# Folded squares, respread casts, bounded gathers and chunk-wise first tiles in an eight-core hybrid decoder layer

## Chip, cores and metric

The kernel runs on the 8 cores of one Trainium2 chip. The metric is the device time of the slowest core, in microseconds (us). Times from the profile are those of one profiled execution, taken on its slowest core (core 6).

## What is computed

One decoder layer over two sequences of 8192 tokens with 1024 features. Inputs and outputs are float32. The layer is three sub-layers, each between two RMS norms and with a residual add:

```python
x = x + 0.5 * rms_norm(swiglu(rms_norm(x, ffn1_pre_g), ffn1_w_gu, ffn1_w_down), ffn1_post_g)
y = hybrid_mixer(rms_norm(x, mix_pre_g), w_in, conv_w, ..., w_o)
x = x + rms_norm(y, mix_post_g)
x = x + 0.5 * rms_norm(swiglu(rms_norm(x, ffn2_pre_g), ffn2_w_gu, ffn2_w_down), ffn2_post_g)
```

`swiglu` has 2816 hidden features. The mixer is half a gated linear recurrence (a convolution of width 4, two block-diagonal gates, a scan along the sequence) and half attention with 8 heads over a window of 128 tokens; both halves are normed and multiplied with `w_o`.

## The kernel before, in words

**Tiles.** A tile is 512 tokens, with its features on the partitions: 8 chunks of 128 features. Each core makes 18 passes of a feed-forward layer (FFN), `s` = 0 to 17. Passes 0 to 12 are the first FFN of a tile each (some cores have empty tiles ahead, so that the recurrence starts warm), and the last ones are the second FFN; which weights passes 13 to 15 use depends on the core, so GpSimd picks them by an indirect gather (`picked_load`). Mixer work rides on the passes: the recurrence of tile `z` in pass `z+1`, attention of the five tiles a core owns in passes 11, 12, 13, 15, 16 (`i` = 0 to 4), and the projections with `w_o` in passes 12 to 16.

**A pass** is 22 tiles `gu` (gate and up: 8 + 8 matmuls of 128x512 each, L634 and L640) and 8 tiles `down` (22 matmuls each, L664). Passes 0 and 1 run as a pair on the same weights. For a gate ScalarE makes the tanh (L803), and VectorE two products (L1036, L1042); a PSUM bank of gates is free again after its first product. `down` is drained by ScalarE: a copy (L812) and a square (L824).

**Norms.** An RMS norm needs the sum of squares over all features, that is over partitions. ScalarE squares 8 chunks (`sq`, L863), VectorE adds them in pairs (`sa`, L1054, 128x1024 at a time), and TensorE adds the rest over the partitions with a matrix of ones: `fin` (L681), 4 matmuls for 8 chunks, 8 where there is no `sa` (tiles 0 and 1). Then ScalarE makes the reciprocal root (L876, L879) and VectorE the normed chunks (`nr`, L1110): `hnf` for an FFN, `hnm` for the mixer. The post-norm of an FFN sums squares in `sqy`: `ya` (L1047) adds pairs, `sum_y` (L652) multiplies by the ones, 4 or 5 times a pass, in bank 7; `yend` is the last of them and `yn` the root. The norm after `w_o` does the same with `oa` and `sum_o` (L774) for i < 3, and with `sa o` and `fin` for i = 3 and 4. `yr` and `or` (L1069, L1073, L1219, L1223) scale and add the residual.

**Order.** Each engine issues in a fixed order, made by `schedule()`: a pass has 31 positions, gu tiles at 0 to 21, down tiles at 22 to 29, and everything else has a position in the table `PLACES`. An engine takes its own pieces in that order and waits where a piece is not ready.

**Weights.** They stream through a ring of 5 slots (`ring`). SyncE loads them from bfloat16 copies in HBM; a load is issued when the tile five uses earlier is done. In the pair of passes 0 and 1 GpSimd casts the float32 weights on load (L1265) and SyncE stores the copies back (L1404). The other weights are cast HBM to HBM by GpSimd in 56 pieces (`cast_plan`, at 6 positions a pass: 0, 4, 8, 21, 25, 29), and behind the same GpSimd queue stand `hg` (gathers of normed tiles, L1339, L1341), `hl`, `zg` (the gather of a residual tile, L1372) and `xcopy`: 24 copies of 256 KB of inputs into `z_save`, three a pass in passes 2 to 9, so that one gather can find them. `hg(0)` stands at position 0.129 of pass 10 and waits for the last gu tile of that pass.

**Start.** SyncE loads tiles 0 and 1 in halves (`xload_half`). GpSimd waits for the first half, casts weight 0 in, waits for the second, and casts weights 1 to 4 in. The order then has: norm of tile 0, `gu(0,0)`, the norm sums of tile 1, `gu(0,1)`, `gu(1,0)`. The first gu tile of a pass waits chunk by chunk for `hnf` in its gate, then does its up.

Of the kernel before, what the change touches and what calls it, by code (L numbers as in the profile page):

```python
# [18 lines left out]
NT = 512  # L19
# [22 lines left out]
        "sq f": [-1.064, -1.009, -0.579, -0.377, .053, .548, .557, .787], "fin f": [.913], "nr f": [.189, .264,  # L42
        .293, .417], "sq f 2": [37.691, 38.076, 39.479, 40.174, 42.098, 44.425, 45.416, 45.631], "fin f 2":
        [50.143], "nr f 2": [45.586, 47.438, 49.002, 58.563], "xload": [-5.259, 7.42, 8.069, 8.42, 22.375, 39.878,
        44.456, 46.704], "yn": [60.056, 60.274], "sa f 2": [39.868, 43.723], "ya 0": [45.426, 48.029, 48.172,
        58.573], "ya 1": [45.239, 47.525, 56.023, 60.411]},
    2: {
        "yr 0": [-0.924, -0.558, -0.361, .117, .148, 2.194, 2.393, 4.573], "sq mx 0": [1.579, 3.15, 3.951, 4.634,
# [1581 lines left out]
```

## Time and profile before

| what | value |
|---|---|
| median of 3 runs | 2599.03 us (2596.27 to 2600.65) |
| the profiled execution | 2601.06 us, span 2599.5 us |
| spans of the 8 cores | 2586.2 to 2599.5 us |
| TensorE busy | 2493.7 us (96%), 11884 matmuls |
| VectorE busy | 1606.2 us (62%) |
| ScalarE busy | 1445.8 us (56%) |
| granted TensorE clock, mean of core 6 | 0.987 |
| HBM | 454.72 MB read, 93.06 MB written, 211 GB/s |

The span runs from the first to the last instruction of a core; the difference of 1.56 us to the execution's time lies around it. The granted clock is a share of 2.4 GHz: 1.00 is 2.4 GHz and 0.50 is 1.2 GHz. Matmuls overlap, so that the mean of one is longer than its share of the time.

### The profile page before, as it was taken

How to read it: one execution, taken by the hardware profiler on the slowest of the kernel's cores; microseconds unless marked ns; L12 is line 12 of the kernel's file. 1: busy time of each engine (PE TensorE's matmuls, PEld its weight loads, DVE VectorE, ACT ScalarE, POOL GpSimd, SP SyncE). 2: the span in 40 equal slices, each digit the busy share in tenths (PEclk: the TensorE clock that was granted, in tenths of full speed). 3: DMA queues.
4: the chain of work that ended last, by engine and by line, in shares of the span. 5: the costliest groups of instructions: out<-in, count | busy, mean ns of one | idle time of the engine just before them, and what ended most of it. 6: DMA issues, size and time to landing. Idle time of an engine off the chain costs nothing.

```text
span 2599.5 us, 41414 instructions; the slowest of 8 cores (2586.2 to 2599.5 us)
## 1 busy us (share of the span) xinstructions
PE 2493.7 (96%) x11884; PEld 1128.5 (43%) x11884; DVE 1606.2 (62%) x2626; ACT 1445.8 (56%) x2423; POOL 216.9 (8%) x262
## 2 busy tenths in 40 slices
PE   6999999999999999999999999999999999799797
PEld 2444444444444444444444444444444444344243
DVE  4431877565656565656564776777875767577352
ACT  3122595646463737373736586785774758567421
POOL 1110000000000000000001000001222323000000
PEclk9999999999999999999999999999999999899898
DMA  9976677676868676767867676555557665365444
GB/s 204 172 160 146 154 181 187 179 192 174 207 171 214 174 213 174 218 183 229 206 209 200 202 198 193 184 182 183 192 164 240 208 200 185 120 211 158 134 157 135
DMA packets 177243, 480.47 MB, mean 185 GB/s; under 512 B 27712, under 2 KB 36032, under 8 KB 173568
## 3 DMA queue, kind: packets, MB, share of 16 engines
q1 hardware_dynamic: 135072, 356.67, 43.7%
q0 software_dynamic: 41952, 121.16, 22.5%
q8 instruction: 104, 1.70, 0.3%
q14 instruction: 115, 0.94, 0.1%
HBM read 454.72 MB, written 93.06 MB: 211 GB/s over the span
## 4 chain that ended last, share of the span: by engine, by line
PE 86%; DMA 4%; DVE 4%; ACT 3%; issue 3%; DVEq 0%; ACTq 0%; SPq 0%; POOLq 0%
PE ps L634 25%; PE ps L640 24%; PE ps L664 23%; PE ps L620 9%; DMA s_ring<-bd 2%; PE ps L681 1%; DMA s_ring<-bgu 1%; PE ps L696 1%; PE ps L744 1%; DVE s_hnf L1110 1%; PE ps L652 1%; PE ps L754 1%; DVE s_hnm L1110 0%; DVE s_y L1069 0%; DMA s_X<-xs 0%
## 5 line engine op out<-in xcount | busy, mean ns | idle before, releaser
L634 PE MATMUL ps<-s_hnf,s_ring 128*128 128x512 bf16 x3168 | 758.9, 381 | 26.9 <-DVE s_hnf L1110 15.6
L640 PE MATMUL ps<-s_hnf,s_ring 128*128 128x512 bf16 x3168 | 752.4, 381 | 0.0
L664 PE MATMUL ps<-s_act,s_ring 128*128 128x512 bf16 x2992 | 660.3, 379 | 11.2 <-DMA s_ring<-bd 9.6
L803 ACT ACTIVATE s_sg<-ps 128x512 f32<-128x512 f32 x396 | 235.3, 594 | 480.1 <-PE ps L634 477.2
L634 PEld LDWEIGHTS ps<-s_hnf,s_ring 128*128 128x128 bf16 x3168 | 306.9, 98 | 408.5 <-issue 53.3
L1036 DVE SCALAR_TENSOR_TENSOR s_sg<-s_sg,ps 128x512 f32<-128x512 f32 x396 | 270.9, 684 | 331.2 <-ACT s_sg L803 329.6
L640 PEld LDWEIGHTS ps<-s_hnf,s_ring 128*128 128x128 bf16 x3168 | 311.1, 98 | 377.3 <-issue 7.0
L664 PEld LDWEIGHTS ps<-s_act,s_ring 128*128 128x128 bf16 x2992 | 291.0, 98 | 365.2 <-issue 18.8
L1042 DVE TENSOR_TENSOR s_act<-ps,s_sg 128x512 bf16<-128x512 f32 x374 | 258.6, 692 | 74.8 <-PE ps L640 50.2
L620 PE MATMUL ps<-s_hnm,s_ring 128*128 128x512 bf16 x832 | 194.0, 382 | 5.3 <-DVE s_hnm L1110 5.0
L863 ACT ACTIVATE s_sqn<-s_X 128x512 bf16<-128x512 f32 x252 | 151.4, 624 | 65.0 <-DVE s_X L1073 42.9
L812 ACT ACTIVATE s_y<-ps 128x512 f32<-128x512 f32 x136 | 80.1, 589 | 162.5 <-PE ps L664 162.4
L1110 DVE SCALAR_TENSOR_TENSOR s_hnf<-s_X,s_vec,s_rs_n 128x512 bf16<-128x512 f32 x136 | 93.4, 745 | 92.0 <-ACT s_rs_n L879 91.7
L620 PEld LDWEIGHTS ps<-s_hnm,s_ring 128*128 128x128 bf16 x832 | 80.8, 98 | 105.3 <-issue 11.9
L1069 DVE SCALAR_TENSOR_TENSOR s_y<-s_y,s_gh,s_rs_y 128x512 f32<-128x512 f32 x136 | 99.8, 744 | 35.9 <-ACT s_rs_y L840 35.9
L885 ACT ACTIVATE s_xl<-ps 128x512 f32<-128x512 f32 x64 | 37.9, 595 | 132.1 <-DVE s_xl L1117 90.3
L803 ACT ACT_TABLE_LOAD x68 | 87.2, 1283 | 31.5 <-PE ps L634 30.6
L1054 DVE TENSOR_TENSOR s_sqn<-s_sqn 128x1024 bf16<-128x1024 bf16 x78 | 53.6, 687 | 82.0 <-ACT s_sqn L863 49.9
L1125 DVE SCALAR_TENSOR_TENSOR s_xc<-s_xl,s_vec,s_xc 128x512 f32<-128x512 f32 x128 | 96.0, 750 | 10.6 <-DVE s_xc L1125 0.5
L1110 DVE SCALAR_TENSOR_TENSOR s_hnm<-s_X,s_vec,s_rs_n 128x512 bf16<-128x512 f32 x120 | 83.4, 744 | 28.0 <-ACT s_rs_n L879 27.1
L1047 DVE TENSOR_TENSOR s_sqy<-s_sqy 128x512 bf16<-128x512 bf16 x68 | 28.5, 422 | 116.5 <-ACT s_sqy L824 116.3
L1278 POOL DMA_INDIRECT s_ring<-bgu,s_table x66 | 66.7, 1011 | 259.8 <-PE ps L640 155.3
(169 smaller groups left out, 2292.4 us busy)
## 6 DMA issues: line engine op xcount, KB each, us to landing
s_ring<-bgu SPq DMA_DIRECT2D x286, 512.0 KB, 4.7
s_ring<-bd SPq DMA_DIRECT2D x208, 352.0 KB, 3.5
s_ring<-bwin SPq DMA_DIRECT2D x114, 256.0 KB, 3.6
s_X<-xs SPq DMA_DIRECT2D x80, 256.0 KB, 3.9
z_save<-s_X SPq DMA_DIRECT2D x32, 512.0 KB, 5.1
s_ring<-wgu POOLq DMA_DIRECT2D x22, 512.0 KB
bgu<-s_ring SPq DMA_DIRECT2D x22, 512.0 KB, 8.2
bgu<-wgu POOLq DMA_DIRECT2D x22, 512.0 KB, 9.6
```

Source lines behind the costliest of these rows:

```text
L620: ins = pe.matmul(bank[:, 0:rhs.shape[2]], lhsT=slot(key)[:, kk * 128:(kk + 1) * 128], rhs=rhs[:, kk, :], start=(kk == 0), stop=(kk == 7))
L634: ins = pe.matmul(bg[:], lhsT=w[:, kk * 256:kk * 256 + 128], rhs=hnf[s % 2][:, kk, :], start=(kk == 0), stop=(kk == 7))
L640: ins = pe.matmul(bu[:], lhsT=w[:, kk * 256 + 128:kk * 256 + 256], rhs=hnf[s % 2][:, kk, :], start=(kk == 0), stop=(kk == 7))
L664: ins = pe.matmul(bank[:], lhsT=w[:, kk % HJ * 128:(kk % HJ + 1) * 128], rhs=act_of(s, kk), start=(kk == 0), stop=(kk == NJ - 1))
L803: ac.activation(out=sg[n % 2][:], in_=ps[2 * (n % 2)][:], func=AF.Tanh, scale=0.5).then_inc(*S["sig"](s, j))
L812: ac.activation(out=y_of(s, m), in_=bank[:], func=AF.Copy)
L863: ac.activation(out=square_of(kind, t, m), in_=src, func=AF.Square).then_inc(*S["osq"](kind, t, m))
L1036: ve.scalar_tensor_tensor(out=sg[n][:], in0=sg[n][:], scalar=1.0, in1=ps[2 * n][:], op0=ALU.add, op1=ALU.mult).then_inc(*S["gmul"](s, j))
L1042: ve.tensor_tensor(out=act_of(s, j), in0=ps[2 * n + 1][:], in1=sg[n][:], op=ALU.mult).then_inc(*S["act"](s, j))
L1069: ve.scalar_tensor_tensor(out=yt, in0=yt, scalar=gh[:, g + n:g + n + 1], in1=(rs_o if s == 1 else rs_y)[:], op0=ALU.mult, op1=ALU.mult).th ...
L1110: ve.scalar_tensor_tensor(out=dst, in0=src, scalar=vec[:, col + kk:col + kk + 1], in1=rs_of(kind)[:], op0=ALU.mult, op1=ALU.mult).then_inc ...
L1125: ve.scalar_tensor_tensor(out=x_c[:], in0=xl[:, c, kk:kk + NT], scalar=cw(c, kk), in1=x_c[:], op0=ALU.mult, op1=ALU.add).then_inc(*S["cv"] ...
```

## The change

- **Folded squares.** In passes 2 to 13 (`y_folded`) VectorE folds the four pairs of squares of the post-norm into one pair, by three adds of 128x1024, and `yend` does both remaining matmuls. `oa` and `sum_o` do the same for i < 3. `sa` folds eight squares by three adds instead of two, so that `fin` has 2 matmuls instead of 4. The norms `f 16`, `f 17`, `o 3` and `o 4` get no adds at all and 8 matmuls.
- **Chunk-wise first tiles** (`gu_by_chunk`). In passes 0 and 1 the first tile does gate and up of each chunk as it comes; in passes 16 and 17 the first two tiles do.
- **Casts respread.** The 56 pieces are placed by `PLACES`, 7 in pass 2, 5 in each of passes 3 to 11, 4 in pass 12; the signal is split for gu and down weights; the 4 pieces for `lp` move from pass 0 to the end of the pair.
- **Bounded gathers.** `xcopy` goes; `zg(0..2)` gathers from the input and then, having waited for it, from `z_save`, and on each core the rows of one of the two are out of bounds and skipped.
- **Start.** Weights 0 and 1 are cast in without a wait, the others behind tile 1's second half; tile 1's load waits for tile 0's first half; the loads are cut at 1024 elements; the norm sums and most of the norm of tile 1 stand ahead of `gu(0,0)`.
- `PLACES` is new throughout; the waits for `ident` move to its first use.

```diff
 def y_terms(s):
-    return ([(0, 2), (2, 4), (4, 6), (6, 8)] if s < 2 else [(0, 3), (2, 5), (4, 7), (6, 8)] if s < 14 else
+    return ([(0, 2), (2, 4), (4, 6), (6, 8)] if s < 2 else [(0, 8), (1, 8)] if y_folded(s) else
             [(0, 3), (2, 5), (4, 7), (6, 7), (7, 8)])
...
 def alone(kind, t):
-    return (kind, t) in (("f", 0), ("f", 1))
+    return (kind, t) in (("f", 0), ("f", 1), ("f", 16), ("f", 17), ("o", 3), ("o", 4))
...
+CAST_FIRST = {2: 0} | {s: 7 + 5 * (s - 3) for s in range(3, 13)} | {13: 56}
+CASTS = {s: cast_chunks()[CAST_FIRST[s]:CAST_FIRST[s + 1]] for s in range(2, 13)}
...
+            def gu_by_chunk(s, tiles):
+                for j in tiles:
+                    pe.wait_ge(*loaded(("gu", s, j)))
+                    if gate_before(s, j):
+                        pe.wait_ge(*gate_before(s, j))
+                    if up_before(s, j):
+                        pe.wait_ge(*up_before(s, j))
+                for kk in range(8):
+                    pe.wait_ge(*S["hn"]["f", s, kk])
+                    for j in tiles:
+                        w, pair = slot(("gu", s, j)), gu_turn[s, j] % 2
+                        gate = pe.matmul(ps[2 * pair][:], lhsT=w[:, kk * 256:kk * 256 + 128], ...)
+                        up = pe.matmul(ps[2 * pair + 1][:], lhsT=w[:, kk * 256 + 128:kk * 256 + 256], ...)
...
             def sa(kind, t, h):
-                ve.tensor_tensor(out=sqn[:, 4 * h:4 * h + 2, :], in0=sqn[:, 4 * h:4 * h + 2, :],
-                                 in1=sqn[:, 2:4, :], op=ALU.add).then_inc(*S["sqa"](kind, t, h))
+                more = 4 if h == 1 else 2
+                ve.tensor_tensor(out=sqn[:, 0:2, :], in0=sqn[:, 0:2, :], in1=sqn[:, more:more + 2, :],
+                                 op=ALU.add).then_inc(*S["sqa"](kind, t, h))
...
+                if i < 3:
+                    po.indirect_dma_start(out=xt, out_offset=None, in_=xs_rows, ...,
+                                          bounds_check=16 * 128 - 1, oob_is_err=False).then_inc(*S["g_x"](i))
+                    po.wait_ge(*S["g_x"][i])
...
-            def xcopy(n, m):
-                po.dma_start(out=z_save[128 * n:128 * (n + 1), cols], in_=xs[13 + n][:, cols]).then_inc(*S["xcp"](n, m))
```

The places that the prediction speaks of, before and after:

```
pass 0:     fin f (tile 1)  .913 -> -2.59       nr f  .189, .264, .293, .417 -> -21.033, -2.949, -0.331, .14
pass 2:     cast                -> 9.372 ... 26.918 ; the 4 pieces for lp: 59.324, 59.839, 63.56, 64.59 of the pair
pass 3-10:  cast  0, 4, 8, 21, 25, 29 -> -0.407, 2.172, 6.1, 9.1, 26.848     hg(0) .129 -> 6.193
            ya  24.219, 25.443, 28.694, 30.694 -> 24.788, 27.469, 29.264     yend .129 -> .684
pass 15:    sq f  28.743 ... 30.18 -> 29.191 ... 29.845 (down 7 is at 29)    nr f  30.346 ... -> 30.317 ...
pass 16:    yr  -0.982, -0.733, -0.708, -0.676, ... -> -1.318, -1.008, -0.776, -0.586, ...   fin mx  1.386 -> 1.547
pass 17:    yn  .01 -> .738
```

## Rows read from the trace of the kernel before

**Rows 1.** The page's list of busy time by engine.

```profile
PE 2493.7 (96%) x11884; PEld 1128.5 (43%) x11884; DVE 1606.2 (62%) x2626; ACT 1445.8 (56%) x2423; POOL 216.9 (8%) x262
```

**Rows 2.** Waits of TensorE, core 6: total us, times, longest us.

```profile
PE ps L681 <- DVE s_sqn L1054: 22.2, 7, 9.6
PE ps L634 <- DVE s_hnf L1110: 15.6, 10, 7.1
...
PE ps L664 <- DMA s_ring<-bd: 9.6, 8, 2.4
PE ps L634 <- DMA s_ring<-bgu: 6.9, 3, 3.0
```

**Rows 3.** TensorE by line: xcount, busy us, mean ns, idle before.

```profile
L681 PE MATMUL ps<-s_sqn,s_ones 128*128 128x512 bf16 x168 | 48.0, 398 | 33.9 <-DVE s_sqn L1054 22.2 <-ACT s_sqn L863 11.6
...
L652 PE MATMUL ps<-s_sqy,s_ones 128*128 128x512 bf16 x76 | 28.4, 382 | 7.9 <-ACT s_sqy L824 6.2 <-DVE s_sqy L1047 1.6
```

**Rows 4.** The chain that ended last, undisturbed down tiles of pass 17: start, us.

```profile
2542.25 18.99 PE ps L664 x88
```

**Rows 5.** Stretch by stretch: us, busy of each engine, clock, DMA share, GB/s.

```profile
1400.00:1450.00 50.00, 43.16 (x198) 18.74 (x196) 28.98 (x47) 23.65 (x40) 3.09 (x4) 0.97 0.86 219
```

**Rows 6.** Time line, start of the kernel: start, us, instruction, idle before.

```profile
9.16 0.74 POOL L1265 DMA_DIRECT2D s_ring<-wgu  x1 [6.86 <-DMA s_X<-xs]
...
17.25 5.39 DVE L1110 SCALAR_TENSOR_TENSOR s_hnf<-s_X,s_vec,s_rs_n 128x512 bf16<-128x512 f32 x8 [10.78 <-ACT s_rs_n L879]
22.60 4.61 SPq L1404 DMA_DIRECT2D bgu<-s_ring  x2
...
22.77 3.57 PE L634 MATMUL ps<-s_hnf,s_ring 128*128 128x512 bf16 x8 [7.13 <-DVE s_hnf L1110]
...
39.77 2.89 PE L640 MATMUL ps<-s_hnf,s_ring 128*128 128x512 bf16 x8
```

**Rows 7.** DMA queues between 14 and 22 us: packets, MB, share.

```profile
q1 hardware_dynamic: 319, 1.27, 51.4%
q0 software_dynamic: 316, 0.62, 50.8%
```

**Rows 8.** DMA issues between 1360 and 1450 us: size, us to landing.

```profile
bd<-wd POOLq DMA_DIRECT2D x5, 352.0 KB, 18.2
```

**Rows 9.** DMA issues between 900 and 1300 us.

```profile
s_ring<-bgu SPq DMA_DIRECT2D x73, 512.0 KB, 4.9
...
bd<-wd POOLq DMA_DIRECT2D x9, 352.0 KB, 8.0
```

**Rows 10.** Time line, pass 15 to 16, TensorE.

```profile
2260.53 5.22 PE L634 MATMUL ps<-s_hnf,s_ring 128*128 128x512 bf16 x8 [3.44 <-DVE s_hnf L1110]
2265.55 2.75 PE L640 MATMUL ps<-s_hnf,s_ring 128*128 128x512 bf16 x8
...
2273.57 0.59 PE L681 MATMUL ps<-s_sqn,s_ones 128*128 128x512 bf16 x2 [1.39 <-DVE s_sqn L1054]
```

**Rows 11.** Time line, pass 16 to 17: TensorE, then ScalarE.

```profile
2462.01 5.22 PE L634 MATMUL ps<-s_hnf,s_ring 128*128 128x512 bf16 x8 [2.90 <-DVE s_hnf L1110]
...
2476.47 1.89 PE L634 MATMUL ps<-s_hnf,s_ring 128*128 128x512 bf16 x8
...
2467.36 1.28 ACT L803 ACT_TABLE_LOAD   x1 [6.70 <-PE ps L634]
...
2473.29 0.60 ACT L803 ACTIVATE s_sg<-ps 128x512 f32<-128x512 f32 x1
```

**Rows 12.** VectorE by line and form.

```profile
L1054 DVE TENSOR_TENSOR s_sqn<-s_sqn 128x1024 bf16<-128x1024 bf16 x78 | 53.6, 687 | 82.0 <-ACT s_sqn L863 49.9 <-ACT s_sqn L1000 31.7 <-issue 0.3
...
L1047 DVE TENSOR_TENSOR s_sqy<-s_sqy 128x512 bf16<-128x512 bf16 x68 | 28.5, 422 | 116.5 <-ACT s_sqy L824 116.3
```

**Rows 13.** The residual gathers: ns min/median/max, first and last start; issue to landing.

```profile
L1372 POOL DMA_INDIRECT s_X<-z_save,s_table x5: 936/942/1294, 1671.7 to 2404.7; - x5
...
DMA to landing us min/median/max: 10.0/10.5/11.3
```

More of the change, by code:

```diff
@@ L41 @@
     0: {
[L42 to L46, printed above, removed]
@@ L173, with cast_chunks @@
     17: {
-        "yr": [1.8, 2.152, 8.44, 10.77, 16.05, 16.11, 18.59, 20.41], "zst": [11.172, 22.077, 24.082, 29.504],
-        "yend": [-0.22], "yn": [.01], "ya": [23.5, 24.325, 27.334]},
-}
+        "yr": [1.8, 2.152, 10.599, 11.445, 16.05, 18.59, 20.41, 31.633], "zst": [11.435, 12.73, 22.077, 29.504],
+        "yend": [-0.168], "yn": [.738], "ya": [22.389, 24.085, 31.643]},
+}
+def cast_chunks():
+    out = [("w_in", "win", n, 0, 1024) for n in range(4, 14)] + [("w_o", "wo", n, 0, 1024) for n in range(8)]
+    out += [("w_2g", "wgu2", j, 0, 2048) for j in range(NJ)]
+    return out + [("w_2d", "wd2", m, h * HJ * 128, HJ * 128) for m in range(8) for h in range(2)]
@@ L179, in att_pass @@
+CAST_FIRST = {2: 0} | {s: 7 + 5 * (s - 3) for s in range(3, 13)} | {13: 56}
+CASTS = {s: cast_chunks()[CAST_FIRST[s]:CAST_FIRST[s + 1]] for s in range(2, 13)}
+CASTS[0] = [("w_lru", "win", n, 0, 1024) for n in range(4)]
 def att_pass(i):
@@ L212, in norm_pieces @@
     if not alone(kind, t):
-        out["sa " + kind] = [("sa", kind, t, h) for h in range(n // 4)]
+        out["sa " + kind] = [("sa", kind, t, h) for h in range(3 if n == 8 else 1)]
     return out
@@ L243, in finish_pieces @@
     if i < 3:
-        out["oa"] = [("oa", i, m) for m in (0, 2, 4, 6)]
-    else:
-        out["sa o"] = [("sa", "o", i, h) for h in range(2)]
+        out["oa"] = [("oa", i, m) for m in (2, 4, 6)]
     return out
@@ L262, in pass_pieces @@
         out["xload"] = [("xload", s + 1, m) for m in range(8)]
-    if 2 <= s < 10:
-        out["xcopy"] = [("xcopy", n, s - 2) for n in range(3)]
+    if s in CASTS:
+        out["cast"] = [("cast", s, n) for n in range(len(CASTS[s]))]
     for i in range(NMIX):
@@ L343, in side_groups @@
     return out
-def cast_plan():
-    chunks = [("w_in", "win", n, 0, 1024) for n in range(4, 14)] + [("w_o", "wo", n, 0, 1024) for n in range(8)]
-    chunks += [("w_2", "wgu2", j, 0, 2048) for j in range(NJ)]
-    chunks += [("w_2", "wd2", m, h * HJ * 128, HJ * 128) for m in range(8) for h in range(2)]
-    plan = {(0, 4 + 4 * n): [("w_lru", "win", n, 0, 1024)] for n in range(4)}
-    slots = (0, 4, 8, 21, 25, 29)
-    for n, chunk in enumerate(chunks):
-        plan.setdefault((2 + n // 6, slots[n % 6]), []).append(chunk)
-    return plan
 class Signal:
@@ L421, in emit @@
     down_at = {n: p for p, n in down_turn.items()}
-    casts = cast_plan()
-    cast_total = {}
-    for chunks in casts.values():
-        for group, *_ in chunks:
-            cast_total[group] = cast_total.get(group, 0) + 1
+    cast_last = {chunk[0]: chunk[1:] for s in sorted(CASTS) for chunk in CASTS[s]}
+    pace, tile = {}, None
+    for p in order:
+        if p[0] in ("gu", "down"):
+            tile = p
+        elif p[0] == "cast":
+            pace[p[1:]] = tile
     with contextlib.ExitStack() as stack:
@@ L673, in yend @@
             def yend(s):
-                sum_y(s, y_terms(s)[-1][0])
+                for term, after in y_terms(s):
+                    if after == 8:
+                        sum_y(s, term)
             def fin(kind, t):
@@ L1274, in picked_load @@
                 po.wait_ge(*S["back%d" % (kept % NSLOT)][weights[kept][0]])
-                last = [c for where in sorted(casts) for c in casts[where] if c[0] == "w_2"][-1]
-                po.wait_ge(*S["w_2"][last[1:]])
+                group = "w_2g" if name[:3] == "wgu" else "w_2d"
+                po.wait_ge(*S[group][cast_last[group]])
                 both = bgu[index] if name[:3] == "wgu" else bd[index][col // (HJ * 128)]
@@ L1287, in position, with cast @@
                     picked_load(u)
-            def chunk(s, n):
-                for group, name, index, col, cols in casts.get((s, n), ()):
-                    po.wait_ge(*(S["gate"][s, n] if n < NJ else S["dhalf"][s, n - NJ]))
-                    po.dma_start(out=bf16_copy(name, index, col, cols), in_=given[name][index][:, col:col + cols],
-                                 max_dma_last_dim=4096).then_inc(*S[group](name, index, col, cols))
+            def cast(s, n):
+                group, name, index, col, cols = CASTS[s][n]
+                kind, t, at = pace[s, n]
+                po.wait_ge(*S["gate" if kind == "gu" else "dhalf"][t, at])
+                po.dma_start(out=bf16_copy(name, index, col, cols), in_=given[name][index][:, col:col + cols],
+                             max_dma_last_dim=4096).then_inc(*S[group](name, index, col, cols))
             def gu(s, j):
@@ L1297, in gu @@
                     position(stored(("gu", s, j)))
-                chunk(s, j)
             def down(s, m):
@@ L1388, in gpsimd @@
             does = {"gu": gu, "down": down, "lp": lp, "gp": gp, "q": q, "k": k_, "v": v, "op": op, "hg": hg, "hl": hl, "zg": zg,
-                    "xcopy": xcopy}
+                    "cast": cast}
             for p in order:
@@ L1416, in load @@
                 else:
-                    group = "w_lru" if key[0] == "lp" else "w_in" if name == "win" else "w_o" if name == "wo" else "w_" + name[-1]
-                    last = [c for where in sorted(casts) for c in casts[where] if c[0] == group][-1]
-                    sp.wait_ge(*S[group][last[1:]])
+                    group = ("w_lru" if key[0] == "lp" else "w_in" if name == "win" else "w_o" if name == "wo" else
+                             "w_2g" if name[:3] == "wgu" else "w_2d")
+                    sp.wait_ge(*S[group][cast_last[group]])
                 sp.dma_start(out=ring[u % NSLOT][:, 0:cols],
```

183 lines of the change are left out of this document (110 added, 73 removed), and 197 rows, old and new, of the table PLACES.

## Prediction

> **What bounds the kernel now.** I read the busy list first: TensorE is busy for 96% of the span, VectorE for 62% and ScalarE for 56% [rows 1]. So a matmul that goes away is time saved wherever TensorE does not wait, and work added to VectorE is free unless it is late at one place. Then the list of TensorE's waits, which shows where the other 105.8 us (2599.5 - 2493.7) are. 16.5 us (9.6 + 6.9) are waits for weights that had not landed; 37.8 us (22.2 + 15.6) are waits for norms, at the start and at the passes 15 to 16 and 16 to 17, where there is no other work to put between [rows 2]. 11.6 us more are the wait for the first squares [rows 3]. The rest, 39.9 us, is the tail after the last matmul and many small waits. Last the stretches: in 1400 to 1450 us TensorE was busy for 43.16 of 50 us with the DMA engines at 0.86, and the clock fell to 0.97 of 2.4 GHz on the mean, that is 0.03 x 50 = 1.5 us at the 1.2 GHz level, entered after these waits [rows 5].
>
> **Matmuls removed.** y sums: 12 passes x (4 - 2) = 24 of the 76 at L652. `fin`: 16 norms `mx` and 14 norms `f` (2 to 15) x (4 - 2) = 60 of L681 [rows 3]. `sum_o`: by the code 3 x (4 - 2) = 6 of 12. In all 90, in stretches where TensorE has other work. 16 are added (`f 16`, `f 17`, `o 3`, `o 4`, 4 each), in the two boundaries, costed there. One is worth 18.99 / 88 = 0.216 us, from 88 matmuls in a row [rows 4]: 90 x 0.216 = 19.4 us.
>
> **Adds.** An `sa` of 128x1024 takes 0.687 us, a `ya` of 128x512 0.422 us [rows 12]. 30 norms get one `sa` more (20.6 us), four lose both (-5.5), 12 passes and 3 `oa` groups go from 4 x 0.422 to 3 x 0.687 (+0.37 each, 5.6 us): VectorE does 20.7 us more in 2600, from 62 to 63%. What hides it is the gu and down tiles. The new dependency is that ScalarE may square `down` 4 and 6 only after the fold before them, instead of after a matmul; the bank of a down tile is free four tiles later, 14 us, so the fold has slack. If that cover were gone, each add would cost its 0.69 us. Bounds 0 and 20.7 us; I take 1.5, for VectorE is late in a few places only.
>
> **Ring waits.** The casts stand at six fixed positions, three in the down phase, where `xcopy` also moves; and `hg(0)` at position 0.129 of pass 10 waits for the last gu tile, with all casts of that pass behind it on GpSimd's queue. The trace shows the bunch: between 1360 and 1450 us five casts took 18.2 us to land [rows 8], where nine took 8.0 us between 900 and 1300 us [rows 9]. After, three of a pass's five casts stand ahead of `hg(0)`, four lie in the gu phase some 10 us apart, and the 24 copies are gone (6.3 MB read and as much written). Bound from above: all 16.5 + 1.5 = 18.0 us; from below 0, if other transfers hold the loads. I take 13, nearer to the upper, for the casts are what stands out in the rows. This also is what separates core 6 from the fastest core (2586.2): 13.3 us.
>
> **Start.** Before: the chunks of tile 0 were made from 17.25 to 22.64, and weight 0, issued at 9.16, landed at 22.6, as the store that waits for it shows; TensorE began at 22.77 and ended its third gu tile, with the up of `gu(1,0)` from 39.77, at 42.66 [rows 6]. So the weight was as late as the last chunk. It shared the engines with the X loads: 316 packets of the cast and 319 of the X loads moved in the same 8 us, with 0.62 and 1.27 MB [rows 7].
>
> The Trainium skill (DMA: Bandwidth & Descriptors, section SWDGE vs HWDGE vs iDMA) says that an engine takes turns between the software and the hardware queue. By that rule the two weights now issued first take turns from tile 0, which speaks against this part; the packets above do take turns, so it is in the term below already, and the sum by rule and by row is one.
>
> After: GpSimd's two casts cost 2 x 256 packets, tile 0 and 1 twice the packets of half the size. Both engines' shares in [rows 7] give 8 x 16 x 0.508 / 316 = 0.206 us for a packet of the cast and 8 x 16 x 0.514 / 319 = 0.206 us for one of X, of 4 KB on the mean (1.27 MB / 319). Tiles 0 and 1 are 4.2 MB, 1024 packets: (1024 + 512) x 0.206 / 16 = 19.8 us of all engines, with some 4 us before they run full and a reserve of 2: tile 1 has landed at about 25.7. Its last squares and sums take 2.7 more, and they now stand ahead of `gu(0,0)`: TensorE starts at 28.4, later than 22.77, but then has three tiles without a wait. The gate at 22.77 took 3.57 us for 8 matmuls, 0.427 each, the 1.2 GHz level; at the later restart in [rows 10] 8 and half of the next 8 ran so (5.22 us, paced by chunks, then 2.75), 12 in all. So 12 x 0.427 + 36 x 0.216 = 12.9, and the third tile ends at 41.3 + 0.16 (the modelled end): gain 1.2, bounds -2 and +4.
>
> **Pass 15 to 16.** The chain is `fin o`, 16 products and adds of `or`, squares of tile 16, `fin f`, `nr f`, and TensorE at 2260.53 [rows 10]. Without `sa` the root after `w_o` comes 0.6 earlier and `or` ends another 0.6 earlier; two of VectorE's products of `yr` move behind the first chunks (1.3) and `sa` is gone (0.4): in sum TensorE starts 2.9 earlier, at 2257.6. The clock is at 1.2 GHz there, as before, and 32 matmuls run dense: 12 x 0.427 + 20 x 0.216 = 9.4 us, done at 2267.0. But the next thing is `fin mx`, which waited until 2273.57 before [rows 10]: it needs the last `yr`, behind the products of `gu(16,0)`, whose gate is now complete only at 2266.3, against 2265.55 before. Table load 1.28, tanh 0.60 [rows 11], two products and an add at 0.7 each, a square 0.6, `sa` 0.69 and the signals between: 2272.1. Gain 1.4; bounds -1 and 5.
>
> **Pass 16 to 17.** The same: 0.5 (8 matmuls after `w_o` instead of 4 and a wait) + 0.6 + 1.4 from the two `sa` = 2.5 earlier, TensorE at 2459.5 instead of 2462.01. The dense run ends at 2468.9, not at 2473.0. What is late next is ScalarE: gate 0 is complete at 2468.2, where before its table load began at 2467.36 [rows 11]. Behind it come the tanh, two changes of table for `yn`, and the second tanh, which ended 6.5 us after that start (2473.29 + 0.60 - 2467.36). Its gate bank is then free at 2475.5, and the fourth gu tile, which began at 2476.47, cannot start earlier. Gain 1.0 of the 4.1 that the chunk-wise tiles promise; bounds -2 and 4.
>
> **Gathers.** The second gather waits for the first on GpSimd. A real one lands after 10.0 to 11.3 us [rows 13], and the picked weight loads of passes 13 and 14 stand behind it on the cores that take inputs there. The ring looks four tiles ahead, 4 x 16 x 0.216 = 13.8 us, and a load takes 4.9 [rows 9], so 8.9 of 10.5 us are hidden, twice. An empty gather is nowhere in the trace: at least its issue, 0.94 us, at most a full one, 10.5 [rows 13]. I take 1 us in all, bounds 0 and 5. The Trainium skill (DMA: Bandwidth & Descriptors, Anatomy of one DMA) fits 2.0 us plus the bytes for such a transfer; by it the empty one would be hidden wholly.
>
> **Sum.** -19.4 - 13 - 1.2 - 1.4 - 1.0 + 1.5 + 1 = -33.5 on the span of 2599.5: 2566.0. Around it lie 1.6, and the profiled execution was 2.0 above the median (2601.06 against 2599.03): 2565.6; I write 2565. A change under 0.2% (5.2 us) can't be told from none here.
>
> **Rivals.**
> - *Ring waits stay.* The loads then wait for stores and tile loads, not for casts; four casts now lie in 10 gu tiles. For: the waits at 1400 us fall where `hg`, the stores and a new pass meet. Against: the cast's 18.2 us. 2565 + 13 = 2578. Chance 0.2.
> - *All go, and small ones with them.* 18.0 instead of 13, and the new places remove 8 of the 39.9 us of tail and small waits: 2565 - 5 - 8 = 2552. Chance 0.17.
> - *The change does little.* TensorE waits for the third `sa` where it did the two matmuls: `fin` stands in TensorE's order and now depends on a longer fold. 30 fins and 12 `yend` at 0.5 us give back 21 us, and the ring waits stay in part: 2592, still just faster. Chance 0.07.
> - *Slower: the folds block the down banks.* Place: the squares of `down` 4 and 6 on ScalarE, in passes 2 to 13, behind VectorE's in-order queue, where a fold stands behind conv and scan work. If the fold is later than the 14 us of four banks, TensorE stands still. It decides from 33.5 / 12 = 2.8 us a pass; at 4 us a pass 2613. VectorE at 62% speaks against it. Chance 0.05.
> - The forecast: 0.51, own range 2557 to 2573.
>
> Faster 0.91, same 0.04, slower 0.05. The range takes in the first two rivals and leaves out the last two and the tails: 2550 to 2584.
>
> **What would show it.** 11810 matmuls, 128 at L681 (with the `hnp` ones), 52 at L652 and 6 at L774; ring waits under 6 us and casts landing in under 10 us around pass 10 to 11; TensorE's first gu at 28, not 23; 32 matmuls without a gap at the starts of passes 16 and 17, at first at 1.2 GHz, followed by waits for `s_sqn` and `s_sg`. Wrong it would be by waits of TensorE on `s_sqn` or `s_sqy` in passes 2 to 13, by ring waits at new places, or by a start well after 28.

## Result and profile after

The changed kernel took 2577.84 us in the median, against 2599.49 of the kernel before on the same chip. The ratio is 0.9920 with a 95% interval of 0.9907 to 0.9934: 21.7 us or 0.8% faster. The profiled execution took 2575.36 us, its span 2573.8 (core 2; the cores lie between 2560.6 and 2573.8). Medians, here and below, are over all executions of a kernel, ratios and intervals over its fast ones alone: in some executions the cores of a die show a lower granted clock and take longer, as in one of the six of the changed kernel (2763.33 us, clock 0.91 to 0.93 on four cores).

The list of busy time by engine, after; it answers to [rows 1]:

```profile
PE 2476.9 (96%) x11810; PEld 1120.8 (44%) x11810; DVE 1622.5 (63%) x2633; ACT 1456.0 (57%) x2430; POOL 209.2 (8%) x241
```

74 matmuls fewer and 16.8 us less of TensorE's time. The rest of the gain, some 5 us, is in the waits. TensorE's waits after, core 2 (total us, times, longest us), beside [rows 2]:

```profile
PE ps L715 <- ACT s_sqn L897: 31.5, 13, 13.3
PE ps L666 <- DVE s_sg L1071: 8.3, 6, 2.3
PE ps L625 <- DMA s_hnf<-hn_save,s_table: 7.0, 1, 7.0
PE ps L641 <- DVE s_hnf L1156: 6.7, 2, 3.8
PE ps L715 <- DVE s_sqn L1096: 6.5, 2, 5.9
PE ps L666 <- DMA s_ring<-bgu,s_table: 4.0, 1, 4.0
PE ps L666 <- DMA s_ring<-bgu: 3.6, 3, 2.2
```

The waits on plain loads of `bd` are gone, those on `bgu` are about halved (6.9 to 3.6 us), and two stand in the list that the kernel before did not have or had at 0.6 us: 7.0 us for the gather of normed tiles and 4.0 us for a picked weight load.

[Rows 2] are of the slowest core, and the forecast of the ring waits leaned on them, so here is the same sum made over all eight cores of both profiled executions (mean us of one core, from each core's time line of TensorE):

| | before | after | |
|---|---|---|---|
| TensorE busy, ends overlapped | 2488.6 | 2472.0 | -16.6 |
| waits for weight slots | 10.3 (6.2 to 17.2) | 4.9 (0.5 to 9.2) | -5.4 |
| wait for the gather of `hn_save` | 0 | 6.8 | +6.8 |
| `s_sqn`, behind the start | 22.3 | 17.1 | -5.2 |
| `s_hnm` and `s_sqy` | 12.8 | 6.3 | -6.5 |
| `s_sg` | 2.7 | 8.1 | +5.4 |
| start, small waits, `s_hnf`, tail | 55.2 | 52.9 | -2.3 |
| span | 2591.8 | 2568.1 | -23.7 |

And by stretch, from the first down matmul of one pass to that of the next, mean of eight cores: to passes 0/1 -1.4; on to pass 9 -7.9; 9 to 10 -3.0; 10 to 11 -0.7; 11 to 15 -4.4; 15 to 16 -2.9; 16 to 17 -2.5; from there to the end -0.9. Of the 10.3 us of slot waits before, 7.9 stood between 1240 and 1450 us, around passes 10 and 11. After, none stand there; 0.7 us stand at 337 to 350 us, 1.0 near 1190 and 2.7 at 1827 to 1838. The casts near pass 10 land sooner than before: on core 2, between 1310 and 1400 us, in 7.5 us (last number), where those between 1360 and 1450 took 14.9 before.

```profile
bd<-wd POOLq DMA_DIRECT2D x2, 352.0 KB, 7.5
```

The new wait in pass 10, where q of pass 11 reads the gathered tiles. TensorE, then GpSimd (start, us, instruction, idle before):

```profile
1378.21 0.59 PE L730 MATMUL ps<-s_xcb,s_wgb 128*128 128x512 bf16 x2
1385.76 3.26 PE L625 MATMUL ps<-s_hnf,s_ring 128*128 128x512 bf16 x8 [6.95 <-DMA s_hnf<-hn_save,s_table]
...
1376.44 1.07 POOL L1386 DMA_INDIRECT s_hnf<-hn_save,s_table  x1 [78.01 <-DMA tail_save<-s_hnm]
```

The gather goes out at 1376.44, behind the store that it waits for, and its reader stands 2 us behind it in TensorE's order. The first `q` had moved from -1.394 to -5.071, nearly four down tiles earlier. In the kernel before the same gather started at 1394.87 and its first reader at 1412.09, 17.2 us behind it (core 6).

### The profile page after: what moved, and what is told of

It is laid out like the page before. It is cut to its first block, busy times and chain, and to the rows that moved or that the text cites. A ratio compares the mean times of both kernels' runs of the same rounds, so it can differ in the third digit from the quotient of the medians.

```text
span 2573.8 us, 41205 instructions; the slowest of 8 cores (2560.6 to 2573.8 us)
## 1 busy us (share of the span) xinstructions
PE 2476.9 (96%) x11810; PEld 1120.8 (44%) x11810; DVE 1622.5 (63%) x2633; ACT 1456.0 (57%) x2430; POOL 209.2 (8%) x241
## 4 chain that ended last, share of the span: by engine, by line
PE 86%; DMA 5%; DVE 4%; issue 3%; ACT 2%; DVEq 0%; SPq 0%; POOL 0%; ACTq 0%; POOLq 0%
PE ps L696 25%; PE ps L666 24%; PE ps L672 24%; PE ps L625 9%; DMA s_ring<-bgu 1%; PE ps L730 1%; DMA s_X<-xs 1%; PE ps L715 1%; DVE s_y L1115 1%; PE ps L778 1%; DMA s_X<-xs,s_table 1%; DVE s_hnm L1156 1%; PE ps L790 1%; DMA s_ring<-bgu,s_table 0%; DMA z_save<-s_X 0%
## 5 line engine op out<-in xcount | busy, mean ns | idle before, releaser
L666 PE MATMUL ps<-s_hnf,s_ring 128*128 128x512 bf16 x3120 | 740.6, 380 | 16.1 <-DVE s_sg L1071 8.3
L672 PE MATMUL ps<-s_hnf,s_ring 128*128 128x512 bf16 x3120 | 738.2, 379 | 0.0
L666 PEld LDWEIGHTS ps<-s_hnf,s_ring 128*128 128x128 bf16 x3120 | 301.8, 98 | 385.0 <-issue 33.9
L672 PEld LDWEIGHTS ps<-s_hnf,s_ring 128*128 128x128 bf16 x3120 | 305.7, 98 | 369.5 <-issue 2.7
L1115 DVE SCALAR_TENSOR_TENSOR s_y<-s_y,s_gh,s_rs_y 128x512 f32<-128x512 f32 x136 | 99.8, 744 | 28.4 <-ACT s_rs_y L874 28.3
L1096 DVE TENSOR_TENSOR s_sqn<-s_sqn 128x1024 bf16<-128x1024 bf16 x100 | 68.6, 686 | 70.0 <-ACT s_sqn L897 69.6
L625 PE MATMUL ps<-s_hnf,s_ring 128*128 128x512 bf16 x360 | 85.2, 384 | 7.0 <-DMA s_hnf<-hn_save,s_table 7.0
```

The source lines that it names most:

```text
L625: ins = pe.matmul(bank[:, 0:rhs.shape[2]], lhsT=slot(key)[:, kk * 128:(kk + 1) * 128], rhs=rhs[:, kk, :], start=(kk == 0), stop=(kk == 7))
L666: ins = pe.matmul(bg[:], lhsT=w[:, kk * 256:kk * 256 + 128], rhs=hnf[s % 2][:, kk, :], start=(kk == 0), stop=(kk == 7))
L672: ins = pe.matmul(bu[:], lhsT=w[:, kk * 256 + 128:kk * 256 + 256], rhs=hnf[s % 2][:, kk, :], start=(kk == 0), stop=(kk == 7))
L1115: ve.scalar_tensor_tensor(out=yt, in0=yt, scalar=gh[:, g + n:g + n + 1], in1=(rs_o if s == 1 else rs_y)[:], op0=ALU.mult, op1=ALU.mult).th ...
```

## Experiments

Ratios are against the kernel before on the same chip. Differences from the changed kernel are taken between ratios (0.001 is 2.6 us). An interval reaches 2.6 to 4.6 us to either side, so that a difference of 2 to 5 us between two kernels lies within overlapping intervals; where one is read all the same, the waits or stretches of the trace carry it. Stretches and sums of waits are means of the eight cores of the profiled execution.

**1. The reads of q late again.**

```diff
-"q": [-5.071, .22, 1.081, 1.222]
+"q": [-1.394, .22, 1.081, 1.222]
```

> The changed kernel with one number changed: q(0,0) stands at -1.394 of pass 11, as before, not at -5.071. Theory (the wait for the gather of normed tiles at 1385.76, 6.95 us, and the slow clock after it, come from q standing 3.7 down tiles earlier while its gather starts when tile 9's store has landed): the wait for s_hnf<-hn_save at L625 goes from 7.0 to under 1 us and the time falls by 6 to 9 us against the changed kernel's 2577.8, to about 2570. Rival (the cause is the DMA traffic there, other waits for weights take its place): the L625 wait goes, waits for s_ring rise by as much, and the time stays within 2 us of the changed kernel.

2574.55 us, ratio 0.9900 (0.9882 to 0.9917), 3.3 us less than the changed kernel by the medians and 5.2 by the ratios. The intervals overlap; the mean span is 2.9 us shorter (2565.2 against 2568.1), and the stretch from pass 10 to 11 4.3 us (157.1 against 161.4). The 6.8 us wait is 0, but the waits for slots rise from 4.9 to 8.7, mostly in waits on `bd`, 1.1 to 4.1 us on every core, nearly all about 1385 to 1400 us. So the place of q cost time, but some 3.8 of its 6.8 us had covered weights that are late there too.

**2. No gather of inputs for the mixes 1 and 2** (two cores then add a wrong input tile there; nothing else is left out).

```diff
-                if i < 3:
+                if i < 1:
                     col_x = 2 * NMIX + 2 + i
```

> The changed kernel without the gather from the input, and the wait for it, for i = 1 and 2 (two cores then lack their input tile in passes 14 and 15: that part of the computation is left out). Theory (GpSimd stands 4.5 us behind the first gather, two picked loads are issued late and behind the 2 MB gather, and TensorE waits 4.0 us at 1838): that wait falls under 1 us on every core, and the time by 3 to 5 us, to about 2574. Rival (the wait comes from the place of the second gather, right ahead of picked loads): the wait stays at 3 to 4 us and the time too.

2573.34 us, ratio 0.9903 (0.9887 to 0.9919): 4.4 us, again with overlapping intervals. The wait on picked loads near 1838 is gone on every core (2.7 us on the mean before), and the stretch from pass 11 to 15 is 4.4 us shorter (634.1 against 638.5). The mean span is only 1.4 us shorter, for the gather of normed tiles, at an earlier place, is waited for longer in this execution (7.7 us against 6.8). This is what the wait was, in the changed kernel, core 2, GpSimd and then TensorE:

```profile
1818.68 1.00 POOL L1420 DMA_INDIRECT s_X<-xs,s_table  x1 [1.37 <-issue]
1823.48 1.13 POOL L1425 DMA_INDIRECT s_X<-z_save,s_table  x1 [3.80 <-DMA s_X<-xs,s_table]
1824.91 1.41 POOL L1324 DMA_INDIRECT s_ring<-bgu,s_table  x1 [0.30 <-issue]
1826.62 0.95 POOL L1324 DMA_INDIRECT s_ring<-bgu,s_table  x1 [0.30 <-issue]
...
1837.92 2.43 PE L666 MATMUL ps<-s_hnf,s_ring 128*128 128x512 bf16 x8 [4.04 <-DMA s_ring<-bgu,s_table]
```

On this core the first gather moves nothing, and GpSimd still waits 3.80 us for it. Two weight loads stand behind both gathers, and the second landed too late.

**3. The first tiles of passes 16 and 17 gate first, then up.**

```diff
-                if s >= 16 and j < 2:
-                    if j == 0:
-                        gu_by_chunk(s, (0, 1))
-                    return
```

> The changed kernel, with the first two gu tiles of passes 16 and 17 computed as before: gate by chunk, then up, then the next tile. The same matmuls, another order. Theory of the prediction (the chunk-wise pair completes gate 0 at the same time or later than a plain tile, and tanh, table changes and fin mx stand behind it, so that the dense run is given back as waits): the waits at L666 <- s_sg of 2.3 and 1.0 us in pass 17 vanish, fin mx comes up to 3 us earlier, and the time is 0 to 4 us lower than the changed kernel's, 2574 to 2578. Rival (the dense run is worth what it saves, 4 us a pass): 4 to 8 us slower, 2582 to 2586.

2576.32 us, ratio 0.9915 (0.9899 to 0.9930). The intervals can't part this from the changed kernel, but the stretches can: 15 to 16 takes 199.8 us against 201.1, and 16 to 17 154.1 against 155.7. So both boundaries are shorter without the chunk-wise tiles. The reason stands on the time lines of core 7, first of the changed kernel (TensorE, then ScalarE), then of this one:

```profile
2237.35 0.58 PE L641 MATMUL ps<-s_hnf,s_ring 128*128 128x512 bf16 x1 [3.84 <-DVE s_hnf L1156]
2237.73 0.63 PE L643 MATMUL ps<-s_hnf,s_ring 128*128 128x512 bf16 x1
...
2252.38 1.01 PE L715 MATMUL ps<-s_sqn,s_ones 128*128 128x512 bf16 x2 [5.91 <-DVE s_sqn L1096]
2253.18 2.88 PE L666 MATMUL ps<-s_hnf,s_ring 128*128 128x512 bf16 x8
...
2245.96 1.28 ACT L837 ACT_TABLE_LOAD   x1 [6.10 <-PE ps L641]
```

```profile
2237.98 1.25 PE L662 MATMUL ps<-s_hnf,s_ring 128*128 128x512 bf16 x2 [3.84 <-DVE s_hnf L1152]
2240.57 3.90 PE L662 MATMUL ps<-s_hnf,s_ring 128*128 128x512 bf16 x6 [1.34 <-DVE s_hnf L1152]
...
2251.86 0.59 PE L711 MATMUL ps<-s_sqn,s_ones 128*128 128x512 bf16 x2 [1.27 <-DVE s_sqn L1092]
2252.28 1.89 PE L662 MATMUL ps<-s_hnf,s_ring 128*128 128x512 bf16 x8
...
2244.60 1.28 ACT L833 ACT_TABLE_LOAD   x1 [4.12 <-PE ps L662]
```

Chunk by chunk, 32 matmuls run without a gap, but gate 0 is complete only near their end. The tanh's table load starts at 2245.96 in place of 2244.60, and all that hangs on it is as much later. TensorE then waits 5.91 us in one piece, and the next eight matmuls take 2.88 us, at the 1.2 GHz level at first (granted clock 0.50 up to 2255.2 us), where after a wait of 1.27 us they take 1.89.

**4. The folds alone**: the kernel before with the folded sums of the changed one, at the places of before, an added `sa` between the two old ones. The norms `f 16`, `f 17`, `o 3` and `o 4` are folded too, by three adds, where the changed kernel gives them none; so 98 matmuls go and not 74.

```diff
-        out["sa " + kind] = [("sa", kind, t, h) for h in range(n // 4)]
+        out["sa " + kind] = [("sa", kind, t, h) for h in range(3 if n == 8 else 1)]
...
-                in1=sqn[:, 2:4, :], op=ALU.add).then_inc(*S["sqa"](kind, t, h))
+                in1=sqn[:, more:more + 2, :], op=ALU.add).then_inc(*S["sqa"](kind, t, h))
```

> The kernel before with the folds alone: y sums of passes 2 to 13, the sums after w_o, and three adds for every norm of eight chunks (also f 16, f 17, o 3, o 4); the places are those of before, with the new adds put between. 98 matmuls fewer than before by the code (90 and 8 at the boundaries). Theory: each is worth 0.216 us where TensorE does not wait, 19.4 us in all less 1 to 3 us for later norms at the boundaries: 2580 to 2583, against 2599.5 of before. Rival (VectorE's longer folds hold TensorE back): 5 us or more are lost in waits on s_sqn and s_sqy, over 2585.

2592.95 us, ratio 0.9976 (0.9966 to 0.9987): 6 us of the 21 that 98 matmuls are worth. TensorE's busy time fell by 21.9 us on the mean core (2466.7 against 2488.6), but `s_sqn` waits rise from 22.3 to 37.8 us. Its time line near the last sums of a pass, and then one row of the list of waits (core 2):

```profile
884.78 0.59 PE L716 MATMUL ps<-s_xcb,s_wgb 128*128 128x512 bf16 x2
886.59 0.59 PE L701 MATMUL ps<-s_sqn,s_ones 128*128 128x512 bf16 x2 [1.21 <-DVE s_sqn L1080]
```

```profile
PE ps L701 <- DVE s_sqn L1080: 37.7, 16, 14.3
```

Eight passes, 3 to 10, have this 1.21 us: the sums now wait for the third add. That is 9.7 of the 15.5 us more; the rest is in later passes, about half of it at the two boundaries, where this kernel has adds that the changed one has not. The 1.21 us eat the 6 x 0.216 = 1.3 us that the pass had saved: from the first down matmul of pass 0/1 to that of pass 9 it took 1055.8 us, the kernel before 1055.9, the changed one 1048.0. So the folds alone give nothing in passes 2 to 9. With the new places an undisturbed pass takes 124.2 us, where it took 125.3 before and with the folds alone: 1.1 of the 1.3 us. The new places alone, without the folds, were not run.

**5. Casts at fixed tiles.**

```diff
-CAST_FIRST = {2: 0} | {s: 7 + 5 * (s - 3) for s in range(3, 13)} | {13: 56}
+CAST_FIRST = {s: 6 * (s - 2) for s in range(2, 12)} | {12: 56}
+    PLACES[_s]["cast"] = [0.001, 4.001, 8.001, 21.001, 25.001, 29.001][:6 if _s < 11 else 2]
```

> The changed kernel with the casts to bf16 back at six fixed tiles of passes 2 to 10 and two in pass 11 (0, 4, 8, 21, 25, 29). Theory (respreading the casts is worth little, since on most cores the waits for weight slots came to 7 to 12 us before the change and to 6.6 to 15.3 after it): within 2 us of 2577.8, and the waits for weight slots on passes 2 to 11 within 3 us of those of the changed kernel. Rival (the forecast's own reason: the even spread of the casts is what removes slot waits): 5 to 13 us slower, 2583 to 2591, with waits on s_ring of bgu and bd back in passes 2 to 11.

2579.56 us, ratio 0.9920 (0.9907 to 0.9934), the same as the changed kernel. Waits for slots were 2.6 us on the mean, less than its 4.9, and the waits near 337 and 1190 us are gone. The rival, my forecast's reason, falls as far as the spread goes: with the copies out and `hg(0)` at its new place, spreading the casts brings nothing. Two parts of that reason are not undone here: the copies, which experiment 10 puts back, and the move of `hg(0)` behind the first casts of pass 10, which no experiment takes alone.

**6. The loads of the start in the old order**, and plain first tiles in passes 0 and 1; the norm of tile 1 keeps its new place.

```diff
-                if t:
-                    sp.wait_ge(*S["xld00"][0,])
...
+            po.wait_ge(*S["xld00"][0,])
             cast_load(0)
-            cast_load(1)
-            po.wait_ge(*S["xld14"][1,])
+            po.wait_ge(*S["xld04"][0,])
```

> The changed kernel with the loads of its start in the order of before (weight 0 cast behind the first half of tile 0, weights 1 and on behind the second half, tile 1 not held back) and the first tiles of passes 0 and 1 multiplied gate first, then up. Theory (the start gained nothing: the third tile ended at 42.5 us in both executions): within 1 us of 2577.8. Rival (the forecast's term of 1.2 us for the start, hidden by something later in the profiled execution): 1 to 2 us slower, about 2579.

2590.48 us, ratio 0.9960 (0.9947 to 0.9973): 10.4 us slower than the changed kernel, where I had expected 1 and the rival 2. Both were wrong. TensorE, changed kernel and then this one, core 2:

```profile
27.77 1.10 PE L715 MATMUL ps<-s_sqn,s_ones 128*128 128x512 bf16 x2 [1.38 <-ACT s_sqn L897]
28.81 1.10 PE L715 MATMUL ps<-s_hnp,s_ones 128*128 128x512 bf16 x2
29.71 0.63 PE L641 MATMUL ps<-s_hnf,s_ring 128*128 128x512 bf16 x1
```

```profile
33.08 1.11 PE L712 MATMUL ps<-s_sqn,s_ones 128*128 128x512 bf16 x2 [13.11 <-ACT s_sqn L894]
34.12 1.11 PE L712 MATMUL ps<-s_hnp,s_ones 128*128 128x512 bf16 x2
35.02 2.96 PE L663 MATMUL ps<-s_hnf,s_ring 128*128 128x512 bf16 x8
```

The norm of tile 1 stands ahead of `gu(0,0)` in TensorE's order now. With weights 1 and on requested before tile 1 has landed, tile 1 is late, and everything behind its sums with it. TensorE's first gate matmul comes at 36.8 us on the mean core, against 28.9. The order of loads and the place of the norm are one edit. The plain first tiles cannot be behind the 13.11 us, which stand ahead of them; what they add later was not taken apart.

**7 and 8. Three places of the changed kernel moved**, and then also the plain first tiles of passes 16 and 17. In 7: q late; the gather of inputs one weight load ahead of that of residuals; `yn` of pass 17 at 1.5.

```diff
-"zg": [20.841]
+"xg": [19.9], "zg": [20.841]
...
-"zg": [14.84]
+"xg": [13.9], "zg": [14.84]
...
-"zg": [14.182]
+"xg": [12.9], "zg": [14.182]
```

> The changed kernel with three places moved: the q reads of pass 11 at -1.394 again, the gather of the input tile issued one weight load ahead of the one of saved residuals so that their 4.8 us do not stand in front of the picked loads, and the norm of pass 16's output in pass 17 behind the second tanh (1.5 in place of 0.738). Theory (the three waits add up): -3.3 (q late) -3 (of the 4.0 us wait at 1838) -1 to -2 (of the 3.3 us at 2447 and 2452) = 2569 to 2571. Rival (a wait taken away comes back on the next slot, as part of it did with the q reads alone): 2574 to 2576.

> The last kernel, and also the first tiles of passes 16 and 17 gate first, then up, tile after tile. Theory: the 1.5 us that the plain order gave by itself come on top, 2567 to 2570. Rival (both edits remove the same waits on s_sg): no different from the last kernel within 1 us.

7: 2574.49 us, ratio 0.9897 (0.9880 to 0.9913), hardly more than q late alone. Three cores still wait 3.5 to 6.0 us near 1834: on a core that does gather its inputs (core 3) they land after 9.8 us, and one load between the two gathers doesn't cover that. 8: 2572.51 us, ratio 0.9886 (0.9870 to 0.9903). Against 7 the `s_sg` waits fall from 7.0 to 4.8 us, those on `s_sqn` behind the start from 17.1 to 12.3.

**9. The folds alone, with the last sums one down tile later**, to remove the 1.21 us of experiment 4.

```diff
-"fin f": [25.348], "nr f": [24.915,
+"fin f": [26.348], "nr f": [25.915,
```

> The kernel before with the folds (as in the run of the folds alone, 2592.95 us), and in passes 3 to 10 the last sums of squares of the next tile's norm one down tile later, 26.348 in place of 25.348, with the first product of that norm at 25.915. Theory (the folds gain little without new places because TensorE waits 1.21 us for the last add at this place in ten passes): the waits on s_sqn fall by 8 x 1.21 = 9.7 us, the time to 2583 to 2586. Rival (the norm's chunks are then late for the next pass's first tile): a wait on s_hnf at the first gate matmul of each of these passes takes their place, 2590 to 2595.

2598.29 us, ratio 1.0001 (0.9991 to 1.0011), worse than either expected. The `s_sqn` waits fell by 9.6 us, just as worked out, and others took their place (on the mean core 6.4 us on `s_xcb`, 4.6 on `s_sqy`, 1.9 for slots). TensorE's waits, core 0:

```profile
PE ps L701 <- DVE s_sqn L1080: 28.4, 8, 14.3
...
PE ps L716 <- ACT s_xcb L914: 7.0, 9, 1.1
PE ps L682 <- DMA s_ring<-bd: 6.8, 5, 2.4
PE ps L670 <- ACT s_sqy L843: 6.2, 3, 4.3
PE ps L670 <- DVE s_sqy L1069: 5.5, 8, 1.1
```

VectorE and ScalarE are in order: `nr f` and its root moved into the stretch in which they make `s_xcb` and the y squares, and TensorE waits for those (on core 0 0.82 us for `s_xcb` in each of seven passes). One place can't be mended by itself; the places of a pass have to move together.

**10. The copies of inputs back**, three of 256 KB in each of passes 2 to 9, into a scratch nothing reads.

```diff
+    if 2 <= s < 10:
+        out["xcopy"] = [("xcopy", n, s - 2) for n in range(3)]
...
+            def xcopy(n, m):
+                cols = slice(NT * m, NT * (m + 1))
+                po.dma_start(out=x_copy[128 * n:128 * (n + 1), cols], in_=xs[13 + n][:, cols]).then_inc(*S["xcp"](n, m))
```

> The changed kernel with the copies of before added: in each of passes 2 to 9 three copies of 256 KB of input tiles 13 to 15 into a scratch that nothing reads, at the places of before. Theory (the forecast's first half of the 13 us: the copies and the casts share the DMA engines with the weights, and leaving the copies out removed the slot waits of passes 3 to 9): 2 to 5 us slower than 2577.8, with waits on s_ring of bd near 740, 870, 995, 1120 and 1245 us again. Rival (slot waits of those passes come from the places of the weight loads): within 1 us, and no such waits.

2586.05 us, ratio 0.9948 (0.9932 to 0.9963): 7.3 us slower than the changed kernel by the ratios and 8.6 by the mean spans, more than the theory's 2 to 5. The way up to pass 9 takes 5.3 us more of it. Waits for slots double, 4.9 to 9.6 us, but near 337 to 346 and 1190 to 1200 us (5.7 of the 9.6), not where I had placed them; none come back between 1240 and 1450 us, where most of those of the kernel before stood. TensorE is busy 3.1 us longer, 4.6 us more of its time at the 1.2 GHz level (31.6 against 27.0). The DMA queues of 1180 to 1205 us, core 3, in the changed kernel (packets, MB, share of 16 engines) and then with the copies, with two rows of the issues (us from issue to landing last):

```profile
DMA packets 2026, 5.46 MB, mean 219 GB/s; under 512 B 208, under 2 KB 464, under 8 KB 2024
q1 hardware_dynamic: 1752, 5.08, 61.7%
q0 software_dynamic: 272, 0.36, 14.0%
```

```profile
DMA packets 1922, 5.48 MB, mean 219 GB/s; under 512 B 211, under 2 KB 467, under 8 KB 1920
q1 hardware_dynamic: 1213, 3.94, 51.7%
q0 software_dynamic: 707, 1.51, 40.9%
s_ring<-bgu SPq DMA_DIRECT2D x5, 512.0 KB, 14.2
x_copy<-xs POOLq DMA_DIRECT2D x3, 256.0 KB, 16.0
```

Both moved 5.5 MB. In the second 1.15 MB more of them went through GpSimd's queue (copies and casts) and 1.14 MB less through SyncE's, which brings weights and tiles.

**11 and 12. Kernel 8 with the casts at fixed tiles**, and 12 also with the residual gather behind the picked loads.

```diff
-"xg": [13.9], "zg": [14.84]
+"xg": [13.9], "zg": [16.2]
...
-"xg": [12.9], "zg": [14.182]
+"xg": [12.9], "zg": [15.4]
```

> The kernel of 2572.5 us (q reads late, split gather, plain first tiles in passes 16 and 17), and the casts at the six fixed tiles. In the profile with fixed casts the waits for slots near 337 us (0.5 to 1.8) and 1190 us (0.8 to 3.0) were gone. Theory: those two, 2 to 3 us, come off: 2569 to 2571. Rival (with q late the casts at tile 0 of pass 11 meet the weights of the pass boundary, as in the kernel before near 1400 to 1437): 3 us back there, 2572 to 2575.

> The last kernel, and the gather of the saved residuals one or two picked loads later (16.2 for 14.84 in pass 13, 15.4 for 14.182 in pass 14), so that the picked loads do not stand behind the wait for the input tile (9.6 us on a core that gathers it). Theory: the wait of up to 6 us at 1834 us on three cores goes, 2566 to 2569. Rival (the 2 MB of the input tile themselves hold up the picked loads that follow it in the queue): within 1 us of the last kernel.

11: 2570.67 us, ratio 0.9894 (0.9879 to 0.9909), not to be told from 8. The waits near 337 and 1190 us are gone, as expected, but the time did not follow. 12: 2567.63 us, ratio 0.9883 (0.9868 to 0.9898), the fastest of all by its median, 10 us below the changed kernel, though its interval overlaps those of 8 and 11. The wait for the picked load near 1834 is gone on all cores, and the two cores that gather their input still do: so it was the place of the picked loads behind GpSimd's wait, not the 2 MB. On four cores a wait of 0.2 to 3.0 us on `bwin` stands near there in its place. TensorE's list, core 4, the slowest:

```profile
...
PE ps L665 <- DVE s_hnf L1155: 8.1, 3, 3.8
PE ps L665 <- DVE s_sg L1070: 6.7, 6, 1.6
PE ps L695 <- DMA s_ring<-bd: 5.8, 5, 3.7
PE ps L628 <- DMA s_ring<-bwin: 3.6, 2, 3.0
```

Most of what is left of weight waits (3.7 of 5.5 us) stands between 1385 and 1417 us, the pass boundary with the gathers, and was left as it is.

## Why the prediction held, and where a step failed

The time was forecast at 2565, with 2550 to 2584 around it, and came out at 2578: faster, and inside. But it lies outside the 2557 to 2573 that the forecast gave itself; the stated range held it because it was widened for the first rival. The sum of -33.5 on the span met -25.7 from slowest core to slowest core, -23.7 on the mean core and -21.7 between the medians. One term is off by 14 us, and on the mean core 4.6 of that are made up by the others, above all by small waits that the sum had left out; that is luck and not part of the forecast. The first rival (ring waits stay) had 2578, and that is the time, but not by its mechanism: the slot waits did fall by half, and a wait for a gather took their place.

- **Matmuls.** 11810 as counted. 74 fewer on balance x 0.216 = 16.0 us, TensorE's own time fell by 16.6. But that this arrives at the end isn't a property of the folds: experiment 4 had 98 matmuls less and 6 us less. My third rival (a fin that waits for the third `sa`) is what happens at the old places; the new places remove it, and of such waits of TensorE on `s_sqn` in passes 2 to 10 one is left after, 1.07 us on core 5. My 0.07 for it rested on no row. That its 2592 is the time of experiment 4 (2592.95) is chance, for that kernel has the start, the copies and the gathers of before as well.
- **Ring waits, -13: the step that failed.** The mean core got +1.4 (slots -5.4, the new wait +6.8), and the failure has three parts. First, I took the 16.5 us of core 6; the mean core had 10.3 and no more could go. Second, the cause. The casts, whose 18.2 us to land stood out [rows 8], do land in under 10 us, as forecast. But their spread brings nothing (experiment 5, where those of 1350 to 1440 us land in 10.4 and 12.2 us on cores 3 and 0 and the slot waits are lower still). Nor does it with q late, where no gather's wait covers the weights: between 1370 and 1415 us the slot waits are 3.4 us with fixed casts (kernel 11) and 3.2 without (kernel 8). The copies cost 7 to 9 us when they are put into the changed kernel (experiment 10), where I had them as a side reason. They do not bring back the waits of 1240 to 1450 us, though, and what removed those is not shown: the move of `hg(0)` and the other new places are left, and experiment 1 shows 3 us of them still there once the gather's wait no longer covers them. Third, the gather of normed tiles: I had followed `hg` for what waits behind it on GpSimd's queue, not for its reader, which moved nearly four down tiles up. That cost 6.8 us, of which experiment 1 gives about half back (2.9 us by the mean span, 5.2 by the ratios).
- **Start, -1.2.** -1.4 by the mean core's first down matmul. On core 2 TensorE's first gate matmul came at 29.71 and not 28.4 (28.9 on the mean core), and nine matmuls ran at 0.43 us, where 12 were foreseen. What I had not priced is that, with the norm of tile 1 ahead, the order of the loads is worth about 10 us (experiment 6).
- **Boundaries, -1.4 and -1.0.** -2.9 and -2.5 by stretch, which also hold other sums and places than the boundary itself. What comes late next was named rightly: `s_sqn` at 5.9 us in pass 16 and `s_sg` in pass 17. From the first gate matmul of pass 16 to `fin mx` I had 14.5 us (13.0 before); it took 15.0 (core 7). What I did not draw from it is that the chunk-wise tiles then cost time themselves, 1.4 and 1.6 us (experiment 3). The gain there comes from the rest of the change, the dropped `sa` and the new places, which were not taken apart.
- **Adds, +1.5.** Hardly anything is seen of them in passes 2 to 13 (the 1.07 us above). VectorE is busy 16.3 us longer, forecast 20.7. Instead waits on `s_hnm` and `s_sqy` fell by 6.5 us, the small waits that only my second rival had counted.
- **Gathers, +1.** The place and the mechanism were right, the size was not: 4.0 us on core 2, 2.7 on the mean core, 4.4 us of time (experiment 2). The bound of 5 held it. Core 2 gathers nothing there: it was the empty gather, which I had no row for, that cost it the wait.

The Trainium skill (DMA: Bandwidth & Descriptors, SWDGE vs HWDGE vs iDMA) says that an engine serves the software and the hardware queue in turn. What experiment 10 shows fits that, though not turn by turn: with the same 219 GB/s and about the same number of packets, the software queue's share goes from 14.0 to 40.9% and the hardware queue's MB from 5.08 to 3.94. So in this stretch the 1.15 MB that GpSimd's queue moved more were 1.14 MB less on SyncE's, which carries the weights.

Open: why the slot waits with the copies stand at 337 and 1190 us and not at the ends of the passes, as before the change; what removed the slot waits around passes 10 and 11; and what the new places are worth without the folds, in the passes and in the boundaries.

## What to carry over

A wait list of the slowest core bounds what that core can gain, not the median of many runs: before a wait is entered in a sum, take it over all cores, and name the reader of each transfer as well as what is queued behind it. A transfer that takes long to land is not yet what the others wait for: the casts landed in about half the time, and spreading them was worth nothing. Fewer instructions on the busiest engine are time only if what they wait for is not later; when a stall is removed at one place of an in-order schedule, look for it at the next place of the same engines (10 us went and 14 came back in experiment 9). Let a consumer start early only if that brings forward what the next engine waits for.

## What the runs showed of the hardware

An indirect DMA whose indices are all out of bounds is not free. On core 2 it took 4.8 us from the start of its issue to the release of what waits for it (1818.68 to 1823.48); the sixteen empty ones of the changed kernel took 3.4 to 6.6 us, 4.9 in the median, the eight that did gather 2 MB 10.2 to 13.2 us, 12.0 in the median. So the empty gather costs about two fifths of a full one. The Trainium skill (DMA: Bandwidth & Descriptors, Anatomy of one DMA) gives about 2 us as the fixed cost of a transfer on this path; here, beside the kernel's other transfers, the measured 4.9 decides.
